# Two layers on one core: where GpSimd turns the state-space tiles back, and where VectorE does the two tiles of a pair

**Profiler page.** The page is one execution under the profiler, slowest core; times in us unless marked ns, Lnnn a source line. Parts: engine busy times, 40 slices in busy tenths (PEclk is TensorE's granted clock), DMA queues, the critical chain, the costliest instruction groups (busy, mean ns, idle before and its releaser), DMA issues.

```text
span 2967.5 us, 37386 instructions
## 1 busy us (share of the span) xinstructions
PE 2950.7 (99%) x13302; PEld 2428.2 (82%) x13302; DVE 2013.8 (68%) x2104; ACT 1731.3 (58%) x2454; POOL 494.0 (17%) x422
## 2 busy tenths in 40 slices
PE   9999999999999999999999999999999999999998
PEld 7888888888888888888877778888888888888887
DVE  6767654566667777676789996655566666666666
ACT  6776644547655455555665666544557555555555
POOL 1000110110035233320257660110000000000000
PEclk9999999999999999999999999999999999999999
DMA  8656666756666676666855555666665666666664
GB/s 257 182 160 197 198 201 193 201 184 197 194 194 220 191 224 205 208 221 185 268 186 188 186 177 179 215 208 210 205 203 185 200 195 193 192 192 194 192 191 162
DMA packets 298844, 588.43 MB, mean 198 GB/s; under 512 B 18464, under 2 KB 18480, under 8 KB 298352
## 3 DMA queue, kind: packets, MB, share of 16 engines
q1 hardware_dynamic: 292352, 563.61, 61.3%
q0 software_dynamic: 5952, 22.77, 2.5%
q10 hardware_dynamic: 432, 0.62, 0.1%
HBM read 574.35 MB, written 12.58 MB: 198 GB/s over the span
## 4 chain that ended last, share of the span: by engine, by line
PE 93%; DVE 3%; issue 1%; ACT 1%; DMA 1%; POOL 0%; SPq 0%; DVEq 0%; ACTq 0%; POOLq 0%
PE banks L1729 93%; DVE wlo L1115 1%; DMA raw<-in_w_in 1%; DVE W L1526 0%; ACT whi L610 0%; PE banks L1732 0%; DVE W L1518 0%; DVE banks L1519 0%; DVE banks L1521 0%; ACT L610 0%; ACT G L610 0%; ACT W L610 0%; DVE W L1386 0%; POOL G L516 0%; DVE banks L1520 0%
## 5 line engine op out<-in xcount | busy, mean ns | idle before, releaser
L1115 DVE TENSOR_TENSOR wlo<-raw,whi 128x1024 fp32r<-128x1024 f32 x1047 | 1391.9, 1334 | 863.9 <-ACT whi L610 857.0
L610 ACT ACTIVATE whi<-raw 128x1024 fp32r<-128x1024 f32 (+1 forms) x1049 | 1106.9, 1059 | 1047.5 <-PE banks L1729 937.8
L1729 PE MATMUL banks<-whi,Y 128*128 128x512 f32 x4800 | 1484.4, 389 | 0.3 <-DVE W L1214 0.2
L1729 PEld LDWEIGHTS banks<-whi,Y 128*128 128x128 f32 x4800 | 901.0, 188 | 188.1 <-issue 0.9
L1729 PE MATMUL banks<-wlo,Y 128*128 128x512 f32 x2400 | 933.7, 389 | 0.0
L1729 PE MATMUL banks<-whi,XH 128*128 128x512 f32 x1792 | 706.3, 394 | 7.4 <-DVE wlo L1115 6.9
L1729 PE MATMUL banks<-whi,XL 128*128 128x512 f32 x1792 | 698.1, 390 | 0.0
L1729 PE MATMUL banks<-wlo,XH 128*128 128x512 f32 x1792 | 698.0, 389 | 0.0
L1729 PEld LDWEIGHTS banks<-wlo,Y 128*128 128x128 f32 x2400 | 450.6, 188 | 93.2
L1729 PEld LDWEIGHTS banks<-whi,XH 128*128 128x128 f32 x1792 | 336.5, 188 | 87.0 <-issue 10.6
L1729 PEld LDWEIGHTS banks<-whi,XL 128*128 128x128 f32 x1792 | 336.4, 188 | 71.1
(11 more groups left out here) (256 smaller groups left out, 1187.9 us busy)
## 6 DMA issues: line engine op xcount, KB each, us to landing
raw<-in_w_in SPq DMA_DIRECT2D x383, 512.0 KB, 4.0
raw<-in_w_mlp_up SPq DMA_DIRECT2D x128, 512.0 KB, 3.9
raw<-in_w_mlp_down SPq DMA_DIRECT2D x128, 512.0 KB, 3.8
raw<-in_w_mlp_in SPq DMA_DIRECT2D x128, 512.0 KB, 3.8
raw<-in_w_mlp_out SPq DMA_DIRECT2D x128, 512.0 KB, 3.7
raw<-in_w_branch SPq DMA_DIRECT2D x80, 512.0 KB, 4.6
raw<-in_w_out SPq DMA_DIRECT2D x64, 512.0 KB, 4.3
tables<-G POOLq DMA_DIRECT2D x8, 1024.0 KB, 8.3
```

Of the source, the lines that this page charges most:

```text
L610: return nc.scalar.activation(out_, in_, f, **kw)
L1115: tt(wlo[:, i % RING, :], raw[:, i % RING, :], whi[:, i % RING, :].bitcast(F32), ALU.subtract)\
L1729: return nc.tensor.matmul(out_, l, r, start=start, stop=stop, **kw)
```

**Old kernel.**

- median of 3 runs: 2968.84 us (2968.76 to 2969.53)
- the profiled execution, its own time: 2969.18 us
- its span in the profile: 2967.5 us
- granted TensorE clock, mean: 0.999 of full speed
- TensorE matmul busy: 2950.7 us (99%)
- VectorE busy: 2013.8 us (68%)
- ScalarE busy: 1731.3 us (58%)
- GpSimd busy: 494.0 us (17%)
- 1570 to 1640 us: TensorE / VectorE / ScalarE / GpSimd busy: 68.53 / 69.10 / 36.07 / 54.49 of 70 us

**Reference program.**

```python
bu_re = jnp.einsum('blgh,gph->blgp', u, bb_re)      # 64 groups of 16 channels, 64 complex states each
bu_im = jnp.einsum('blgh,gph->blgp', u, bb_im)
_, _, s_re, s_im = lax.associative_scan(combine, (a_re, a_im, bu_re, bu_im), axis=1)
y = (jnp.einsum('blgp,ghp->blgh', s_re, c_re) - jnp.einsum('blgp,ghp->blgh', s_im, c_im))
y = y.reshape(bsz, seq, S5_WIDTH) + d * xin         # the skip
g = jax.nn.gelu(y)
out = g * jax.nn.sigmoid(g @ w_glu + b_glu)
```

**Patch.** VectorE does both tiles of a pair at one position (unit 3 of the pair's five; the odd tile stood at unit 4). GpSimd's rotation of tile j waits in addition until VectorE has done the low half of the unit at which tile j + 1 stands. The skip moves one unit later, the product with C two units, the stick-breaking attention two units, and the steps behind the last skip one unit.

```diff
-        S5Q, S5D, HQ2, HD2, GQ = 26, 5, 70, 5, 110
+        S5Q, S5D, HQ2, HD2, GQ = 26, 5, 72, 5, 110
...
+        def s5_place(j):
+            return S5Q + S5D * (j // 2) + 3
...
                     pool.wait_ge(S("s5_r_ready"), j + 1)
+                    if j + 1 < S5_TILES:
+                        pool.wait_ge(lo_done, u0[2, "a"] + s5_place(j + 1) + 1)
...
-                yield S5Q + 87
+                yield S5Q + 88
...
-                        yield S5Q + S5D * (j // 2) + 1
+                        yield S5Q + S5D * (j // 2) + 2
                         skip(j // 4 - 1)
-                    yield S5Q + S5D * (j // 2) + 3 + j % 2
+                    yield s5_place(j)
...
-                yield S5Q + 86
+                yield S5Q + 87
                 skip(7)
...
             def s5_out():
                 for i in range(8):
-                    yield S5Q + 2 * S5D * i + 13
+                    yield S5Q + 2 * S5D * i + 15
```

More of the change, by code:

```diff
@@ L917, in s5a @@
                 for h in range(2):
-                    yield S5Q + 88 + h
+                    yield S5Q + 89 + h
                     act.wait_ge(S("s5_g"), 1)
@@ L1576, in s5_g_lo @@
                 for h in range(2):
-                    yield S5Q + 89 + h
+                    yield S5Q + 90 + h
                     dve.wait_ge(S("s5_g_hi"), h + 1)
```

**Estimate beforehand.** The prediction took TensorE to bound the kernel in the state-space tiles' stage. From 2968.8 us it took 5.6 us of waits and 2.6 us of switches, added 4.0 us of remaining waits: 2964.6, say 2965 us, range 2960.5 to 2971.

**Outcome.** About level: a run takes 0.38% more time than it did.

The change made the kernel slower: 2980.18 us, median of 7 runs (2978.1 to 2984.82), against 2969.09 us for the kernel before, measured again beside it; the ratio is 1.0038 with a 95% interval of 1.0026 to 1.0049. The forecast was 2965 us, with a range of 2960.5 to 2971 us.

A forecast was written before the change was run, and what follows sets the result against it.

The forecast's parts named there:

- relief of VectorE: State-space tiles' stage: TensorE waits only 5.6 us, in 7 places, for low halves, so relief brings at most 0.19%.
- short times: Same stage: low-half subtraction 1.23 us against 1722 ns on average, GpSimd's product with the table 1.29 us against 1934 ns.
- pure relief: GpSimd's product laid beside VectorE's next tile: 86 faster subtractions free some 40 us of VectorE, nearly all off the path.
- The block of the pair: Two tiles in a row on VectorE hold back the next low half by 8.1 us; remaining waits about 4 us.
- The lead: VectorE can be about three units of weights ahead, a unit lasting 3.4 us on average, so the block mostly fits.
- Eight switches of matmul shape: TensorE's output product following the input product at one place saves eight switches of 0.33 to 0.35 us, about 2.6 us.
- The strongest way to the other side: VectorE, held at the skip then by a pair, starves TensorE 1.6 us at seven pairs: 2974 us; slower-by-over-0.2% chance 0.15.

**Why the prediction was wrong.**

It was wrong in its sign: 2965 us was forecast, 2980.18 us came, beyond the range. The outcome has two causes, of which each alone is enough to make the kernel slower.

**The main cause: the rotation that was postponed frees the buffer of a table, and the load of that table stands ahead of weight loads in one queue.** GpSimd's wait alone, in the kernel before, took 2986.6 us, 17.4 us more. In its trace a table load leaves 0.03 us after the rotation ends and three weight loads leave right behind it, and ScalarE's waits for weights grow from 45.1 to 106.9 us. With only the table loads moved later in that queue, the same kernel took 2964.6 us, while the kernel before did not change by that edit (2969.0 us). So the whole loss of the wait, and 4.7 us of gain that it hid, hang on the place of the table loads. It is called the main cause because it costs more where the other cause is absent: at the new places without the pair 2985.1 against 2967.6 us, 17.5 us, while the pair costs 9.2 us there once the table loads are moved. The Trainium skill, "DMA: Bandwidth & Descriptors", in "Anatomy of one DMA — SWDGE (gpsimd) path", says that a semaphore wait happens on the issuing sequencer before dispatch, not in the DMA engines. (That section follows a DMA issued by GpSimd; the loads here are issued by SyncE.) The trace agrees: the weights behind the table load were not even issued.

**The second cause: two tiles in a row.** With the table loads later, and so without the first cause, the wait and the pair took 2985.8 us at the old places, against 2964.6 us without the pair; at the new places (product with C and attention two units later, skip one) 2976.9 against 2967.6 us. Of the 21.2 us at the old places 7.1 us are longer matmuls (TensorE busy 2956.2 against 2949.1 us) and 3.8 us waits for the result of the attention's product. The pair holds back the next low half by about 8 us, and TensorE then waited 0.39 us even where VectorE had been early enough to wait 1.41 us for its input, and 2.81 us where it came from a wait of 3.81 us. In the whole change the two causes hide each other: with the table loads moved it gets back only 3.3 us of its 11.1 us, with the pair undone it is slower still (2985.1 us), and with both it took 2967.6 us, no longer slower than before (ratio 0.9984 to 1.0003). Where TensorE waits for whichever comes last, causes do not add up. That does not explain why, with the table loads as they were, the pair makes the kernel 4.9 us faster. By the diff the pair lets the even tile's rotation begin a unit earlier, because the odd tile it waits for stands a unit earlier, and ScalarE waited 66.7 us for weights in place of 79.4; that this is the reason is not shown.

Point by point:

- *TensorE bounds the stage, and relief of VectorE is worth at most 5.6 us.* Borne out: the best run, GpSimd's wait with the table loads moved (2964.6 us), gained 4.7 us, and TensorE's waits for low halves fell from 5.6 to 2.5 us.
- *A low half and GpSimd's product run near their short times when laid apart.* Right: 1722 to 1326 ns and 1934 to 1320 ns on average. (The subtraction of 1.23 us at 1577.58 us, read as one where GpSimd stands still, was not clear of it: a product of 2.28 us began 0.10 us later, and it was GpSimd that took longer. As the short time 1.23 us is right: the median after the change was 1225 ns.) The Trainium skill, "GPSIMD Engine Reference", in "1. Specifications", says that GpSimd shares its SBUF interfaces with VectorE and contends with VectorE instructions that have two SBUF inputs. The trace agrees: the low half, with two, slowed; VectorE's product of a PSUM tile with a table, with one, took 679 ns before and 688 ns beside GpSimd.
- *The step that failed first: the move of the rotation was counted as pure relief, and the sum had no term for what the rotation releases.* It frees the table's buffer; that term measured 17.4 us, or 22.0 us counted from where the kernel comes to without it. The row that shows it was in the trace before: SyncE waited 155.8 us for GpSimd at the table loads.
- *The block of the pair, 8.1 us against a lead of about three units of 3.4 us, mostly fits; 4 us of waits remain.* This term was mis-sized. The pair cost 9.2 us at the new places and 21.2 us at the old ones. The lead was taken too long: 3.4 us is a unit's average with the smaller work between, but while VectorE did a pair TensorE did three units with nothing between them, in 8.5 us. And it was taken as if VectorE could use it all; VectorE cannot begin the pair before TensorE has made the tiles' input, and stood idle up to 1.41 us for it with the low halves ready.
- *Eight switches of matmul shape are saved, 2.6 us.* The size was about right: idle time of the weight loads with no releaser fell from 17.7 us in the run of the wait alone to 14.8 us with the new places added, both with later table loads. It was paid back elsewhere: the new places brought a wait of 2.2 us before the gMLP mixer, and their run was 3.1 us slower.
- *The strongest way to the other side, a wait at the skip and then a whole pair, 2974 us.* It forecast the sign and half of a mechanism. VectorE did wait at the skip, 22.4 us in 7 places. But with the pair undone and the table loads later it waited 25.2 us there and the kernel took 2967.6 us; so the wait at the skip does not starve TensorE by itself, and the pair at the old places, with no wait at the skip, was slowest (2992.1 us). What the skip's wait adds beside the pair no run shows.

**What to carry to other kernels.**

Before a step of an engine off the critical path is postponed, list what it releases: here a buffer, whose reload stood ahead of the critical weights in one in-order stream, and an engine at 17% of the span cost 17 us. Loads that wait for late consumers belong at a place of a shared queue where they no longer wait, or in another queue (which was not tried here); the view of what the queue itself waited for shows it, while the waits of the engines only show "DMA". And two blocks of work with a producer's step between them are not the same as one block: where a ring of four gives the lead, each block has to be shorter than what is left of the lead once its own input has come, counted in the time of the units that follow and not in their average (8.5 us here, where three averages are 10.1 us).

**What the runs showed of the hardware.**

- After the wait of 3.02 us at 1568.57 us TensorE's granted clock was 0.50 of full speed, the lower of its two levels (1.2 of 2.4 GHz), until about 1574.6 us, which makes 0.78 in the slice from 1570 to 1580 us. Single matmuls of 512 columns took 0.63 us in place of 0.39 us:

```profile
1570.02 0.63 PE L1735 MATMUL banks<-whi,XH 128*128 128x512 f32 x1
...
1576.20 0.39 PE L1735 MATMUL banks<-whi,XH 128*128 128x512 f32 x1
```

  The four slow slices of that run (clocks of 0.88, 0.78, 0.83 and 0.83 over 10 us each) lack 1.2 + 2.2 + 1.7 + 1.7 = 6.8 us of full speed, nearly all of the 6.9 us by which its matmuls took longer. It goes with this run's place 4.6 us above the median (its mean clock was 0.997, that of the median run 0.999), but it is not the whole loss: the run of the whole change with later table loads had a wait of 3.03 us at 1571.46 us and a clock of 1.00 in the slices from 1505 to 1850 us, and was still 7.6 us slower than the kernel before. The Trainium skill, "TensorE: Matmul & The Clock Gate", in "What's actually happening", knows just these two levels and ties them to how busy the engine has been; the two waits of the same length show that one such wait does not settle which level follows. A shorter one, 2.29 us up to 1713.47 us in the run of GpSimd's wait alone, was followed by the lower level as well (0.50 from 1715 to 1717 us).
- A queue's waits can be long and free. In the kernel before SyncE waited 155.8 us for GpSimd at the table loads; taking that away changed nothing (2969.0 us): it then waited for low halves instead, 249.8 us in place of 93.6. With GpSimd's wait added, at 208.5 us of the same wait of SyncE, the kernel was 17 us slower.
